# Seven weight tiles instead of four, no block selection for the first 512 tokens, and x loaded ahead of the weights

### What is the reference?

```python
for l in range(DEPTH):                                   # 2
    h = rms_norm(x, pre_mix_norm[l])
    z = h @ w_in[l]                                      # 1024 -> 1932, split in 13 parts
    mix = concat(conv_group(..), pool_group(..), sgu_group(..), nsa_group(..))
    x = x + rms_norm(mix @ w_out[l], post_mix_norm[l])
    h = rms_norm(x, pre_ffn_norm[l])
    f = square(relu(h @ ffn_w1[l]))                      # 1024 -> 4096
    x = x + rms_norm(f @ ffn_w2[l], post_ffn_norm[l])    # 4096 -> 1024

# in nsa_group: which blocks of 64 keys a query attends to
imp = einsum('bhtn,nj->btj', p_cmp, overlap)             # p_cmp: softmax over compressed blocks
forced = (j == 0) | ((back >= 0) & (back < N_LOCAL))     # back = t // 64 - j
imp = where(forced, 1e9, where(back < 0, -1.0, imp))
_, sel = top_k(imp, 8)                                   # of 32 blocks
o = g0 * o_cmp + g1 * attention(q, selected blocks, causal) + g2 * o_window
```

### What does the change do?

- `ws` has 7 buffers instead of 4. The descriptor scratch of software DMAs is set to 4096 bytes, where it was left at its default.
- For group 0 of each layer (`g == 0`) the importance of the blocks is not computed: neither the top-8, nor the transposes of the selection mask, nor its copy into `qx`. The scores of the selected branch then contract over 64 rows instead of 96.
- GpSimd waits for the third part of x of unit 0 before it issues the first weights. A load of `bc` at the end of layer 0 goes behind the loads of x.

```diff
-NWS = 4
+NWS = 7
...
-    nc = bass.Bass("TRN2", target_bir_lowering=False)
+    nc = bass.Bass("TRN2", target_bir_lowering=False, dynamic_dma_scratch_size=4096)
...
-                    if u == NG - 1:
-                        yield mt(u, "feat", 4)
-                        q.wait_ge(*dve_vtok.at(NG - 1, 3))
-                        dma(out=bc[:].rearrange("p a c -> p (a c)"), in_=P["sgu_ln"][1].partition_broadcast(128)).then_inc(*bc_in.inc(1))
                     if u < NU - 1:
                         yield mt(u, "cq", 0)
                         for i in range(4):
                             load_x(u + 1, i, "n1")
+                    if u == NG - 1:
+                        yield mt(u, "sel", 0, 6)
+                        q.wait_ge(*dve_vtok.at(NG - 1, 3))
+                        dma(out=bc[:].rearrange("p a c -> p (a c)"), in_=P["sgu_ln"][1].partition_broadcast(128)).then_inc(*bc_in.inc(1))
...
                 dma(out=identb[:], in_=C["c_ident"]).then_inc(*ident_in.inc())
+
+                q.wait_ge(*xm_in[2].at("n1", 0))
                 for k in range(NWM):
                     load_wm(0, k)
...
+                    cw = 97 if g else 65
...
-                            t = T.matmul(ps[:, h, ti * 97:(ti + 1) * 97], lhsT=PT[0:nk, h, ti * 128:(ti + 1) * 128], rhs=vcmp[0:nk, :], start=True, stop=True)
+                            t = T.matmul(ps[:, h, ti * 97:ti * 97 + cw], lhsT=PT[0:nk, h, ti * 128:(ti + 1) * 128], rhs=vcmp[0:nk, 0:cw], start=True, stop=True)
...
-                    yield mt(u, "sel", 0)
-                    q.wait_ge(*dve_imp.at(u, "selb"))
-                    for ti in range(4):
-                        t = T.transpose(psb[64:96, 3, ti * 128:(ti + 1) * 128], selb[:, ti, :], identb[:])
-                    t.then_inc(*pe_sel.inc(u))
+                    if g:
+                        yield mt(u, "sel", 0)
+                        q.wait_ge(*dve_imp.at(u, "selb"))
+                        for ti in range(4):
+                            t = T.transpose(psb[64:96, 3, ti * 128:(ti + 1) * 128], selb[:, ti, :], identb[:])
+                        t.then_inc(*pe_sel.inc(u))
...
-                        if k:
+                        if k and g:
                             q.wait_ge(*dve_sel.at(u))
...
+                    kr = 96 if g else 64
...
-                            t = T.matmul(ps[:, n % 2, 0:ncol], lhsT=kslc[0:96, kt * 128:(kt + 1) * 128], rhs=qx[0:96, h, c0:c0 + ncol], start=True, stop=not (diag or edge))
+                            t = T.matmul(ps[:, n % 2, 0:ncol], lhsT=kslc[0:kr, kt * 128:(kt + 1) * 128], rhs=qx[0:kr, h, c0:c0 + ncol], start=True, stop=not (diag or edge))
```

More of the change, by code:

```diff
@@ L1427, in mixer @@
                     step(V.tensor_tensor(cden[:, 2], gs[:, :, :, 0], cden[:, 1], op=ALU.mult))
-                    step(V.tensor_tensor(itmp[:], ov[:, :, :, 65:97], cden[:, 1].unsqueeze(3).to_broadcast([128, 4, 4, 32]), op=ALU.mult))
+                    if g:
+                        step(V.tensor_tensor(itmp[:], ov[:, :, :, 65:97], cden[:, 1].unsqueeze(3).to_broadcast([128, 4, 4, 32]), op=ALU.mult))
                     after()
@@ L1432, in mixer @@
                     V.tensor_tensor(oacc[:].rearrange("p t (h d) -> p h t d", h=4), ov[:, :, :, 0:64], cden[:, 2].unsqueeze(3).to_broadcast([128, 4, 4, 64]), op=ALU.mult).then_inc(*dve_imp.inc(u, "out"))
[L1433 to L1446, removed]
+                    if g:
+                        step(V.tensor_reduce(imp[:], itmp[:].rearrange("p h t j -> p t j h"), axis=AX.X, op=ALU.add))
+                        after()
+                        tiles = slice(4 * g, 4 * g + 4)
+                        step(V.tensor_tensor(imp[:], imp[:], selB[:, tiles, :], op=ALU.add))
+                        after()
+                        for ti in range(4):
+                            t = V.max(out=top8[:, ti, :], in_=imp[:, ti, :])
+                        step(t)
+                        after()
+                        step(V.tensor_tensor(imp[:], imp[:], top8[:, :, 7:8].to_broadcast([128, 4, 32]), op=ALU.is_lt))
+                        after()
+                        if g > 1:
+                            q.wait_ge(*pe_sel.at(u - 1))
+                        elif l:
+                            q.wait_ge(*pe_sel.at(NG - 1))
+                        V.tensor_scalar(selb[:], imp[:], NEG, None, op0=ALU.mult).then_inc(*dve_imp.inc(u, "selb"))
@@ L1447, in mixer @@
                     yield mt(u, "conv", 0, 1)
                     values_norm()
-                    yield mt(u, "sel", 0, 1)
-                    q.wait_ge(*pe_sel.at(u))
-                    V.tensor_copy(qx[64:96, :, :], psb[64:96, 3, 0:512].unsqueeze(1).to_broadcast([32, 4, 512])).then_inc(*dve_sel.inc(u))
+                    if g:
+                        yield mt(u, "sel", 0, 1)
+                        q.wait_ge(*pe_sel.at(u))
+                        V.tensor_copy(qx[64:96, :, :], psb[64:96, 3, 0:512].unsqueeze(1).to_broadcast([32, 4, 512])).then_inc(*dve_sel.inc(u))
```

### Where does the old version spend its time?

One profiled execution on the slowest core, in us unless ns is written; L12 is line 12 of the kernel. 1 busy time (PEld: TensorE's weight loads), 2 busy tenths in 40 slices (PEclk: granted clock), 3 DMA queues, 4 the chain that ended last, 5 costly groups with the idle time before them and its releaser, 6 DMA issues.

```text
span 1895.2 us, 31801 instructions; the slowest of 8 cores (1855.0 to 1895.2 us)
## 1 busy us (share of the span) xinstructions
PE 1635.8 (86%) x10399; PEld 789.7 (42%) x10584; DVE 813.6 (43%) x1635; ACT 831.3 (44%) x1685; POOL 455.1 (24%) x825
## 2 busy tenths in 40 slices
PE   4767989998899888988889779998899997899896
PEld 2334434443444334444334333444344443454343
DVE  4644542456314653135553345344561355403422
ACT  3343345353553445534344434544355443564311
POOL 2431441132301332013141133112240131301110
PEclk9768999999899999999899989998999999999998
DMA  9815957898658988489958895878956779546996
GB/s 185 164 56 113 206 100 168 154 206 159 146 99 153 179 161 183 90 162 206 164 106 175 163 200 96 176 142 167 193 102 153 148 148 224 100 79 127 201 155 128
DMA packets 89712, 286.21 MB, mean 151 GB/s; under 512 B 14000, under 2 KB 18864, under 8 KB 89552
## 3 DMA queue, kind: packets, MB, share of 16 engines
q0 software_dynamic: 58928, 193.16, 62.5%
q1 hardware_dynamic: 30048, 90.95, 14.4%
q10 hardware_dynamic: 576, 0.06, 0.0%
HBM read 430.42 MB, written 33.55 MB: 245 GB/s over the span
## 4 chain that ended last, share of the span: by engine, by line
PE 61%; DMA 16%; DVE 8%; issue 7%; ACT 6%; POOL 2%; DVEq 0%; ACTq 0%; POOLq 0%
PE ps L941 18%; PE ps L926 16%; DMA ws<-ffn_w 14%; PE ps L900 6%; PE ps L693 4%; PE ps L713 3%; PE ps L845 3%; PE ps L865 3%; PE ps L843 2%; ACT PT L1094 2%; PE ps L791 2%; PE ps L847 1%; DVE ps L1579 1%; DVE RG L1504 1%; DVE yb L1580 1%
## 5 line engine op out<-in xcount | busy, mean ns | idle before, releaser
L926 PE MATMUL ps<-hT,ws 128*128 128x512 bf16 x1979 | 491.7, 397 | 61.4 <-DMA ws<-ffn_w 49.8
L941 PE MATMUL ps<-ws,fT 128*128 128x512 bf16 x1960 | 484.6, 382 | 24.3 <-DMA ws<-ffn_w 19.9
L653 POOL DMA_DIRECT2D ws<-ffn_w x256 | 141.3, 552 | 1048.2 <-PE ps L941 597.2
L1094 ACT ACTIVATE PT<-ps 128x512 bf16<-128x512 f32 (+3 forms) x544 | 253.7, 493 | 207.1 <-PE ps L865 157.8
L1571 DVE TENSOR_TENSOR fT<-yb 128x512 bf16<-128x512 f32 x256 | 186.6, 735 | 318.4 <-ACT yb L1136 317.4
L926 PEld LDWEIGHTS ps<-hT,ws 128*128 128x128 bf16 x2048 | 196.1, 101 | 302.5 <-issue 105.3
L1136 ACT ACTIVATE yb<-ps 128x512 f32<-128x512 f32 x256 | 152.6, 596 | 297.5 <-PE ps L926 283.9
L941 PEld LDWEIGHTS ps<-ws,fT 128*128 128x128 bf16 x2048 | 187.9, 98 | 214.8 <-issue 27.0
L865 PE MATMUL ps<-vaug,PT 128*128 128x65 bf16 x1648 | 140.4, 197 | 23.9 <-DVE RG L1504 23.6
L865 PEld LDWEIGHTS ps<-vaug,PT 128*128 128x128 bf16 x1648 | 105.0, 100 | 67.8 <-issue 31.9
L713 PE MATMUL ps<-hT,wm 128*128 128x512 bf16 x489 | 115.6, 380 | 4.9 <-ACT gth L1002 2.3
(11 more groups left out here) (229 smaller groups left out, 1941.5 us busy)
## 6 DMA issues: line engine op xcount, KB each, us to landing
ws<-ffn_w POOLq DMA_DIRECT2D x256, 512.0 KB, 7.6
xm<-x SPq DMA_DIRECT2D x32, 512.0 KB, 8.7
wm<-w_out POOLq DMA_DIRECT2D x32, 512.0 KB, 18.5
x_d<-xm SPq DMA_DIRECT2D x32, 512.0 KB, 6.8
xf<-x_d SPq DMA_DIRECT2D x32, 512.0 KB, 16.8
xm<-x_d SPq DMA_DIRECT2D x32, 512.0 KB, 11.3
wm<-w_feat POOLq DMA_DIRECT2D x28, 512.0 KB, 9.7
x_d<-xf SPq DMA_DIRECT2D x16, 512.0 KB, 9.3
```

Source lines behind the costliest of these rows:

```text
L653: dma(out=ws[:, n % NWS, :], in_=src).then_inc(*ws_in[n % NWS].inc(v, k))
L926: t = T.matmul(ps[:, 4 + n % 4, :], lhsT=w, rhs=hT2[:, c, :], start=(c == 0), stop=(c == 7))
L941: t = T.matmul(ps[:, 4 + ti, :], lhsT=fT[:, s8 * 4 + c, ti * 128:(ti + 1) * 128], rhs=ws[:, slot, c * 512:(c + 1) * 512], start=(s8 == 0 a ...
L1094: A.activation(out=PT[:, N % NPT, 0:ncol], in_=ps[:, n % 2, 0:ncol], func=AF.Exp, scale=SCALE).then_inc(*act_p.inc(N))
```

### How long did it take before?

| what | value |
|---|---|
| time, median of 3 runs | 1885.0 us |
| profiled execution: its time, and its span on core 0 | 1896.44 us, 1895.2 us |
| spans of the 8 cores | 1855.0 to 1895.2 us |
| TensorE busy | 1635.8 us, 86% |
| VectorE, ScalarE, GpSimd busy | 813.6, 831.3, 455.1 us |
| granted clock, mean of core 0 | 0.946 |
| software DMA queue | 193.16 MB, 62.5% of the 16 engines' span |
| on the chain that ended last: TensorE / DMA, mostly `ws` | 61% / 16% |
| 16 matmuls of one weight tile, back to back (at 1788 us) | 3.61 us |
| DMA engines busy, 0 to 60 us | 0.92 |

### What happened to the run time?

Faster: a run takes 2.6% less time than it did.

| | before | after |
|---|---|---|
| time, median of 4 executions | 1884.47 us | 1833.9 us |
| ratio, 95% interval | | 0.9744 [0.9706, 0.9781] |
| spans of the 8 cores, profiled execution | 1855.0 to 1895.2 us | 1810.6 to 1832.0 us |
| waits of TensorE for `ws`, mean of 8 cores | 54.7 us | 0 |
| first matmul, mean of 8 cores | 24.3 us | 19.8 us |

The medians differ by 50.6 us, the means that make the ratio by 48.3 us (1881.9 and 1833.6). From the page of the kernel after (its slowest core is core 4; lines 926, 941 and 653 are now 932, 947 and 655): the head, the busy line and groups of part 5.

The account below looks back on a forecast made before the run. The prediction took TensorE to bound the kernel, idle where it waits for feed-forward weights, at the start and for selection. It summed 1885 - 35 - 6 - 4 to 1840 us, range 1812 to 1872 us.

Parts of the forecast that it names:

- three more tiles take away 50 to 60 us of the waits for weights: Feed-forward products: loads start about three tiles of work earlier, so 50 to 60 of 70 us of TensorE's waits go.
- part of it comes back as waits on ScalarE and VectorE, 35 us net: Feed-forward products: with the merged order fixed, part of the gain returns as waits on engines that used the pauses; 35 us counted.
- 6 us from x and the constants ahead of the weights: Kernel start: VectorE's chain to the first normalised rows begins near 10 us instead of 18.02 us; 6 us counted.
- the weights arrive a little later: Kernel start: side effect of loading x and the constants first, with no size of its own, inside the 6 us counted.
- 4 us from the missing selection: First 512 tokens of each layer: a VectorE chain and hand-over go, about 3 us in the first unit, 1 us in the second layer.
- The way to the other side: GpSimd stands at its issues as the scratch holds too few loads; weights late, near 1900 us; slower by over 2%: 0.08.
- The main term: Feed-forward products: the net gain from three more weight tiles, counted as 35 us.
- the other parts: Kernel start and first 512 tokens of each layer: 6 us from x and constants ahead, 4 us from no selection.

Follow-up runs that it names:

- the lead of four: Seven tiles and the small scratch, each weight load still issued four tiles ahead, against the kernel before: 1897.0 us, ratio 1.0002.
- the lead of seven: Weight loads issued seven tiles ahead: whole change, seven tiles alone, whole change without x ahead, whole change with `w_out` behind the copies; 1832.4 to 1837.7 us.

### Why was the prediction right in its time, and where its sum was wrong?

The main cause: each feed-forward weight load is issued three tiles earlier. With seven tiles alone the kernel took 1837.48 us, 0.9691 of the time that the kernel before took on the same chip; with seven tiles, but each load issued where it was with four, it took 1897.0 us, a ratio of 1.0002. TensorE's waits for these weights are 59.4 us in the second and none in the first.

- *Forecast: three more tiles take away 50 to 60 us of the waits for weights.* Right. On the slowest core 69.7 us became none. The loads land no sooner (median 9.1 us, 7.6 us before). They came late where the DMA engines were full with the mixer's weights as well (busy share 1.02 to 1.04): there a load took up to 28.9 us to land, and every wait that could be paired with its load stood behind one that took over 10 us. Loads that GpSimd issued late because it stood in a wait of the mixer account for about a tenth of the waiting time (5.5 of 52.8 us). With each load issued five tiles ahead instead of four, 3.8 us of waits were left in the mean of the cores, so the shortfall was about one tile deep.
- *Forecast: part of it comes back as waits on ScalarE and VectorE, 35 us net.* The give-back is real, and the net is mis-sized. Between two kernels with seven tiles that differ only in how early the loads are issued, 57.3 us of waits went and 17.7 us of other idling came. The part that was left out goes the other way: the same 10584 matmuls took 19.1 us less, at a mean granted clock of 0.957 instead of 0.945, since TensorE no longer came out of these waits at the lower clock. Net 58.7 us of span instead of 35. The returned waits were also not only on ScalarE and VectorE: about half were for one of the mixer's own weights (1.3 us before, 10.8 us after, in the mean of the cores).
- *Forecast: 6 us from x and the constants ahead of the weights.* Wrong in its effect on the time. The first matmul did come 4.5 us earlier in the mean of the cores (19.8 us, 24.3 before), since the constant that VectorE needs landed at 14.13 us instead of 18.02. But the step "the weights arrive a little later" was not followed to its end. In unit 0 the convolution needs copies that GpSimd issues behind four loads of the mixer's output weights. They took 14.6 us to land (7.8 before), the convolution waited 6.9 us for them in the mean of the cores (2.6 before), and the feed-forward block began at 167.3 us, 166.8 before. With these loads issued behind the copies, the copies landed in 2.2 us, the wait was gone and the feed-forward block began at 162.9 us. That this shortens the whole time is not shown: the mean span was 1821.6 us, 1821.9 us without it, on another chip.
- *Forecast: 4 us from the missing selection.* Not seen in unit 0, for the same reason: after the change VectorE had finished its work there at 78.8 us on core 0 and then stood idle for 9.6 us, while the convolution began only at 81.5 us, when the copies had landed. Without the extra tiles, start and selection together gave a ratio of 1.0027 [1.0002, 1.0051]. With them, everything but the earlier x took 1834.7 us, and seven tiles alone 1837.7 us on the same chip. So some 3 us may come from the selection in the second layer or from the next item; no run separates the two.
- *Put at nothing: the load of `bc` that SyncE now issues behind the loads of x.* `bc` is a small table for the gated unit of the second layer, and SyncE had to wait for VectorE before it could load it, with the loads of x behind. The new order lets the loads of x for the second layer start 34 us earlier (633.1 us instead of 667.0 in the mean of the cores). The stretch that follows, in which the selection plays no part, was 3.9 us shorter with seven tiles (113.6 instead of 117.5 us). The edit was not run by itself.
- *The way to the other side: a small descriptor scratch that holds up GpSimd's issues.* Not so: the kernel with seven tiles and the small scratch, but each load issued as late as before, took 1.0002 of the time before, and an issue took 527 ns in the median with either scratch.

So the time came out near the forecast partly by luck: two errors had opposite signs. The main term was 24 us too small (58.7 us instead of 35, on the chip of these runs, where the kernel before is slower), and of the 10 us counted for the other parts the runs show none that is clear of the noise from the earlier x, and at most some 3 us from the selection.

The Trainium skill, "TensorE: Matmul & The Clock Gate", section "HAM oscillation — how this bites in real kernels", tells of matmul bursts that slow down because the engine idled for data between them. The trace agrees: after an idle time of 4.78 us, 8 matmuls took 3.57 us at a granted clock of 0.50, against 1.89 us at 1.00 after an idle time of 0.27 us.

### What carries over to other kernels?

When the median landing time of a prefetched tile fits into its lead and the longest does not, look at where in the program the waits sit: if they gather where another stream loads, a little more lead can remove nearly all of them, with no faster loads: here one tile more left 3.8 of 59.4 us. With a removed wait of TensorE count the slow matmuls behind it, where the rows show the lower clock (here 19.1 us for 57.3 us of waits), and against it the waits that come back (17.7 us). And follow an earlier start up to the next point where two chains meet, before counting it. Here a copy in the same DMA queue decided: the order of that queue moved the feed-forward block by 4.4 us, the earlier x by 2.1 us (169.4 to 167.3 us).

### What did the runs show of the hardware?

- A small transfer inherits the queue it stands in: 33.8 KB copies took 14.6 us behind 512 KB loads of GpSimd's queue and 2.2 us ahead of them, while the same number of copies from SyncE's queue took 3.8 and 4.2 us in the same two kernels. The Trainium skill, "DMA: Bandwidth & Descriptors", section "Queues, rings and completion order", says that each DMA engine takes the queues that have work for it in turn. The trace agrees: the copies of SyncE's queue landed in about 4 us while those of GpSimd's queue took 14.6 us. That within GpSimd's queue the copies wait behind the loads is what the 14.6 and 2.2 us show.
- A lead that is too short does not show in the median: with the lead of four, waits of up to 5.6 us stood beside a median landing time of 7.7 us.
- With a descriptor scratch of 4096 bytes no stall of the issues was seen: seven weight loads were issued in 3.76 us at 71.5 us, behind 20 other loads and copies.
- The kernel before took 1881.9, 1897.5 and 1893.3 us, in the means of its executions, beside the three sets of runs; the four kernels with the lead of seven took 1832.4 to 1837.7 us. Each of these four ran beside one of the sets only, and why the times differ was not tested.
